# An attention accumulator stored by token rest modulo 16 instead of in token order

## The chip, the cores and the metric

The kernel runs on the 8 cores of one Trainium2 chip. Each core computes one batch element, and the cores exchange nothing. The metric is the device time of the slowest core in microseconds.

## The reference, cut to what matters

The program is one decoder layer: a SwiGLU block, a mixer, a second SwiGLU block and a final RMSNorm, on 2048 tokens of width 1024. The mixer adds two branches: a gated linear recurrence (HGRN2) and a dilated sliding-window attention, each multiplied by a gate. The change touches the attention alone:

```
ATT_GROUPS = ((128, 1), (512, 4), (2048, 16))          # (window, dilation) per head group
for g, (window, dilation) in enumerate(ATT_GROUPS):
    o, lse = _dilated_group(q, k, v, window, dilation, slopes)   # query t sees t, t-d, ..., t-window
    outs.append(o); lses.append(lse)
wts = jax.nn.softmax(jnp.stack(lses), axis=0)          # per position and head slot
y_att = jnp.einsum('gbshe,gbsh->bshe', jnp.stack(outs), wts)
merged = (jax.nn.sigmoid(gate_hg) * (y_hg @ w_branch_hg)
          + jax.nn.sigmoid(gate_att) * (y_att @ w_branch_att))
```

The combination by softmax denominators is the same as adding the unnormalised outputs and the denominators of the three groups and dividing once, and that is how the kernel does it.

## The kernel before, in words

**Stages.** First SwiGLU (to about 465 us), then the mixer: recurrence (`hg_proj`, `hg_vog`, `hg_state`), attention (`att_proj`, `att_units`, `att_fin`), `merge_a` (recurrence branch and its gate), `merge_b` (attention branch and its gate), `out_proj`; then the second SwiGLU and the final norm. TensorE changes between the streams by an order written out by hand: `ORDER_PE`, `ORDER_ACT`, `ORDER_DVE`, `ORDER_POOL` and `ORDER_SP` are strings of letters, one letter for a stream and a number for how many of its steps run next. Each engine executes its string strictly in that order (function `interleave`, L120). The strings are the same before and after the change.

**Attention units.** There are 12 of them, `k` = 0 to 11: four head pairs `hp`, and for each the dilations 16, 4 and 1 in this order. Tokens of one unit are ordered by their rest modulo the dilation. TensorE writes scores to two banks (L711), VectorE adds the bias (L1471), ScalarE takes the exponential (L1060), and TensorE multiplies it with the values (L730) into a bank of 128 x 512: 64 rows of outputs and 64 rows that all hold the denominator. A unit has 8 such banks, for x = 0 to 3 and the two heads a = 0 and 1 of the pair, and two PSUM banks are used in turn. TensorE waits on the semaphore `acc` before it reuses one.

**The accumulator** `acc` is an SBUF tile [128, 2, 2048] of float32, in token order. VectorE fills it:
- dilation 16 (L1482): a bank holds 4 rests with 128 tokens each. They are copied to every 16th element of `acc`, 64 bytes apart.
- dilation 4 (L1487): a bank holds one rest modulo 4 with 512 tokens, added to every 4th element, 16 bytes apart.
- dilation 1 (L1492): a bank holds 512 consecutive tokens, added in place.

**The end of a head pair**, `att_fin`, is done in 8 pieces `n` of 512 tokens for one head: ScalarE takes Ln of the denominator rows (L1073) and Exp of its negative (L1076) into one of three `fin` tiles, and VectorE multiplies the 64 output rows by it into `yatt` (bf16, L1502, semaphore `fy`). In `ORDER_DVE` these products are the letter `t`. The last head pair's eight products stand in the piece `A5 u A4 t3 A t2 u2 t B4 t2 B57`, where `u` is `att_units`, `A` `merge_a` (L1512), and `B` `merge_b` (L1522 and L1527 in turn).

**Who reads `yatt`.** The matmuls L778 of `merge_b`. Product number n of it waits for `fy`, for the sum of two products before it (`mBs`, from L1522), and the whole stream waits for the last product of `merge_a` (`mAm`, 32 of them, from L1512):

```
def merge_b():
    pe.wait_ge(s["mAm"], 32)
    ...
        pe.wait_ge(s["fy"], 24 + 2 * tt + 2)
```

The gate matmuls of `merge_b` are L767, those of `merge_a` L746, and the recurrence matmuls of `merge_a` are L754. Where q and k of the attention are evacuated (L1035), ScalarE reads the PSUM bank by rests, 4 or 64 bytes apart or 16 bytes apart by the dilation, and writes runs. V is evacuated by L1045, which reads its bank element after element.

Of the kernel before, what the change touches and what calls it, by code (L numbers as in the profile page):

```python
# [9 lines left out]
AF = mybir.ActivationFunctionType  # L10
ALU = mybir.AluOpType
# [140 lines left out]
def tsl(tt):  # L152
    return slice(tt * 512, (tt + 1) * 512)


def geom(g):
    d = ATT_GROUPS[g][1]
    nb = S // (128 * d)
    units = [(r, nk) for r in range(d) for nk in range(nb)]
    nq = [256 if nk + 1 < nb else 128 for (r, nk) in units]  # L160
    groups, cur, w_ = [], [], 0
    for u in range(16):
        if w_ + nq[u] > 512:
            groups.append(cur)
            cur, w_ = [], 0
        cur.append(u)
        w_ += nq[u]
    groups.append(cur)
    gof, pcol = {}, {}
    for m, grp in enumerate(groups):  # L170
        off = 0
        for u in grp:
            gof[u] = m
            pcol[u] = (m % 4) * 512 + off
            off += nq[u]
    return d, units, nq, groups, gof, pcol
# [38 lines left out]
def engine_streams(nc, st):  # L215
# [16 lines left out]
    s = {name: st.enter_context(nc.semaphore(name)) for name in SEMS}  # L232
# [16 lines left out]
    def place(name, shape, dt, off):  # L249
        size = int(np.prod(shape[1:])) * (4 if dt == F32 else 2)  # L250
        assert off + size <= nc.sbuf_top, (name, off + size - nc.sbuf_top)
        return nc.alloc_sbuf_tensor_at("s_" + name, list(shape), dt, offset=off)
# [44 lines left out]
    acc = place("acc", [128, 2, S], F32, H0 + 32768)  # L297
    tmp = [place("tmp%d" % i, [128, 512], F32, H0 + 53248 + i * 2048) for i in range(2)]
    pT = [place("pT%d" % i, [128, 2048], BF16, H0 + 57344 + i * 4096) for i in range(2)]
    fin = [place("fin0", [128, 512], F32, X0 + 63488)] + [place("fin%d" % i, [128, 512], F32, X0 + 20480 + i * 2048) for i in (1, 2)]  # L300
    y01 = place("yatt01", [128, 2, S], BF16, X0 + 55296)
    y23 = place("yatt23", [128, 2, S], BF16, X0 + 28672)
    yatt = [y01[:, 0, :], y01[:, 1, :], y23[:, 0, :], y23[:, 1, :]]
# [58 lines left out]
    def pv_bank(n):  # L362
        return 6 + n % 2 if n >= KP * 8 else 6
# [5 lines left out]
    def proj_order(k):  # L369

        if k == 0:
            return [(0, 0), (0, 1), (1, 0), (1, 1), (0, 2), (1, 2), (0, 3), (1, 3)]
        return [(s_, tt) for s_ in range(2) for tt in range(4)]

    def res_out(t, d, tt):
        L4 = 512 // d
        return t.rearrange("p (r l) -> p r l", r=d)[:, :, tt * L4:(tt + 1) * L4]
# [443 lines left out]
    def scalar_streams(act):  # L821
        h = act.h
# [240 lines left out]
        def att_fin():  # L1063
            act.wait_ge(s["hy"], 16)
            n = 0
            for hp in range(4):
                for tt in range(4):
                    for a in range(2):
                        f = fin[n % 3]
                        act.wait_ge(s["acc"], 8 * (3 * hp + 2) + 2 * tt + a + 1)  # L1070
                        if n >= 3:
                            act.wait_ge(s["fy"], n - 2)
                        h.activation(out=f[0:64, :], in_=acc[64:128, a, tsl(tt)], func=AF.Ln).then_inc(s["fa"], 1)  # L1073
                        yield
                        act.wait_ge(s["fa"], 2 * n + 1)
                        h.activation(out=f[0:64, :], in_=f[0:64, :], func=AF.Exp, scale=-1.0).then_inc(s["fa"], 1)  # L1076
                        yield
                        n += 1
# [81 lines left out]
    def vector_streams(dve):  # L1160
        h = dve.h
# [280 lines left out]
        def att_units():  # L1442
            dve.wait_ge(s["sp2"], 16)
            dve.wait_ge(s["sp3"], 16)
            npv = 0
            for k in range(12):
                hp, g, b = k // 3, 2 - k % 3, k % 2
                d, units, nq, groups, gof, pcol = geom(g)
                bsb = bias[b]
                dve.wait_ge(s["bias%d" % b], 16 * (k // 2 + 1))  # L1450
                for what, x in plan[k][0]:
                    if what == "s":
                        sn = score_no[k, x]
                        off = sum(nq[u] for u in groups[x])
                        for a in range(2):
                            base_ = bsb[:, a, 0:1]
                            ps_ = base_.ap[0][0]
                            if d == 16:
                                parts = [(0, off, bass.AP(bsb, base_.offset, [[ps_, 128], [0, off // 128], [1, 128]]), 128)]
                            elif off == 512:  # L1460
                                parts = [(0, 512, bass.AP(bsb, base_.offset, [[ps_, 128], [0, 2], [1, 256]]), 256)]
                            else:
                                parts = [(0, 256, bsb[:, a, 0:256], 0), (256, 384, bsb[:, a, 0:128], 0)]
                            if sn:
                                dve.wait_ge(s["aex"], 2 * sn - 1 + a)
                            dve.wait_ge(s["asc"], sn + 1)
                            for lo, hi, bap, i_ in parts:
                                o_ap, i_ap = tmp[a][:, lo:hi], banks[4 + a][:, lo:hi]
                                if i_:
                                    o_ap, i_ap = o_ap.rearrange("p (u i) -> p u i", i=i_), i_ap.rearrange("p (u i) -> p u i", i=i_)  # L1470
                                i = h.tensor_tensor(out=o_ap, in0=i_ap, in1=bap, op=ALU.add)  # L1471
                            i.then_inc(s["abi"], 1)
                            yield
                        continue
                    for a in range(2):
                        bank = banks[pv_bank(npv)]
                        if d == 16:
                            if hp:
                                dve.wait_ge(s["fy"], 8 * hp - 1 + a)
                            dve.wait_ge(s["apv"], npv + 1)  # L1480
                            dst = acc[:, a, :].rearrange("p (i r) -> p r i", r=16)[:, 4 * x:4 * x + 4, :]
                            h.tensor_copy(out=dst, in_=bank[:, :].rearrange("p (r i) -> p r i", r=4)).then_inc(s["acc"], 1)  # L1482
                        elif d == 4:
                            dve.wait_ge(s["acc"], 8 * k - 1 + a)
                            dve.wait_ge(s["apv"], npv + 1)
                            dst = acc[:, a, x:x + 4 * 511 + 1:4]
                            h.tensor_tensor(out=dst, in0=dst, in1=bank[:, :], op=ALU.add).then_inc(s["acc"], 1)  # L1487
                        else:
                            dve.wait_ge(s["acc"], 8 * k - 1 + a)
                            dve.wait_ge(s["apv"], npv + 1)  # L1490
                            dst = acc[:, a, tsl(x)]
                            h.tensor_tensor(out=dst, in0=dst, in1=bank[:, :], op=ALU.add).then_inc(s["acc"], 1)  # L1492
                        npv += 1
                        yield

        def att_fin():
            n = 0
            for hp in range(4):
                for tt in range(4):
                    for a in range(2):  # L1500
                        dve.wait_ge(s["fa"], 2 * n + 2)
                        h.tensor_tensor(out=yatt[hp][a * 64:(a + 1) * 64, tsl(tt)], in0=acc[0:64, a, tsl(tt)], in1=fin[n % 3][0:64, :],  # L1502
                                        op=ALU.mult).then_inc(s["fy"], 1)
                        n += 1
                        yield
# [236 lines left out]
def build_program():  # L1742
    nc = bass.Bass("TRN2", target_bir_lowering=False)
    with ExitStack() as st:
        tensor_streams, scalar_streams, vector_streams, gpsimd_streams, sync_streams, stores_landed = engine_streams(nc, st)
        with nc.Block() as block:
            @block.tensor
            def _(h):
                interleave(ORDER_PE, tensor_streams(Lane(h)))

            @block.scalar
            def _(h):
                interleave(ORDER_ACT, scalar_streams(Lane(h)))

            @block.vector
            def _(h):
                interleave(ORDER_DVE, vector_streams(Lane(h)))

            @block.gpsimd
            def _(h):  # L1760
                interleave(ORDER_POOL, gpsimd_streams(Lane(h)))

            @block.sync
            def _(h):
                sp = Lane(h)
                interleave(ORDER_SP, sync_streams(sp))
                stores_landed(sp)
    return nc
# [76 lines left out]
```

## Time and profile before

| what | us |
|---|---|
| median of 3 runs | 1586.6 (1586.14 to 1587.79) |
| the profiled execution, its own time | 1586.7 |
| its span on the slowest core (core 4) | 1585.1 |
| spans of the 8 cores | 1582.2 to 1585.1 |
| TensorE matmul busy | 1537.2 (97%) |
| VectorE busy | 1023.6 (65%) |
| ScalarE busy | 762.7 (48%) |
| first and last evacuation into `acc` start | 555.5 and 1006.7 |
| first and last product L1502 start | 704.3 and 1011.9 |

The 1.6 us between the span and the execution's own time lie before the first and after the last instruction. Engines are named PE (TensorE matmul), PEld (its weight loads), DVE (VectorE), ACT (ScalarE), POOL (GpSimd) and SP. Times in a row count from the start of the span. A busy share is an average over stages; the ends of matmuls are modelled, since they are pipelined, so two rows of matmuls can overlap.

### The profile page before, as it was taken

Reading aid. Unit: us, or ns where it says so; the run is one execution under the profiler, and the core shown is the slowest. Engines: PE = TensorE matmul, PEld = TensorE weight load, DVE = VectorE, ACT = ScalarE, POOL = GpSimd, SP = SyncE. Lnnn points to the kernel's source line nnn. Section 1 sums busy time; section 2 is a strip of 40 time slices with the busy share of each in tenths; the row PEclk is TensorE's granted clock in tenths of the full one; section 3 lists DMA queues with packets and bytes.
Section 4 is the critical chain, followed back from the end, with each engine's and each line's share of the span. In section 5 each row is a group of like instructions: output and inputs, shape, how many; then the busy total and the mean of one; then the engine's idle time right before and its main releaser. Section 6 shows DMA issues by size and latency. Waiting matters only on the chain.

```text
span 1585.1 us, 27742 instructions; the slowest of 8 cores (1582.2 to 1585.1 us)
## 1 busy us (share of the span) xinstructions
PE 1537.2 (97%) x8830; PEld 762.3 (48%) x8982; DVE 1023.6 (65%) x1651; ACT 762.7 (48%) x1336; POOL 229.4 (14%) x321
## 2 busy tenths in 40 slices
PE   6999999999999999999999999999999999999996
PEld 2444444444444655555565654444444444444443
DVE  4976656665686677745656664554687665565658
ACT  4515315225556777775666755423441541531553
POOL 4101000001351322200000000102510100000124
PEclk9999999999999999999999999999999999999998
DMA  9414314305362010132221213652051430430405
GB/s 252 72 27 67 54 15 58 49 1 85 62 197 76 15 28 2 29 54 44 38 48 30 42 22 51 121 152 67 14 80 27 64 57 0 67 54 1 67 1 213
DMA packets 29612, 95.31 MB, mean 60 GB/s; under 512 B 3232, under 2 KB 5408, under 8 KB 26912
## 3 DMA queue, kind: packets, MB, share of 16 engines
q0 software_dynamic: 23472, 65.19, 25.1%
q1 hardware_dynamic: 6000, 28.34, 5.2%
q8 instruction: 78, 1.28, 0.3%
q14 instruction: 62, 0.51, 0.1%
HBM read 133.52 MB, written 16.78 MB: 95 GB/s over the span
## 4 chain that ended last, share of the span: by engine, by line
PE 90%; DVE 4%; issue 3%; ACT 2%; DMA 1%; POOL 0%; DVEq 0%; ACTq 0%; POOLq 0%
PE bank L514 29%; PE bank L539 18%; PE bank L662 10%; PE bank L676 6%; PE bank L562 4%; PE bank L792 3%; PE bank L746 3%; PE bank L767 3%; PE bank L730 2%; PE bank L460 2%; PE bank L407 2%; PE bank L754 2%; PE bank L778 2%; PE bank L711 2%; PE bank L592 1%
## 5 line engine op out<-in xcount | busy, mean ns | idle before, releaser
L539 PE MATMUL bank<-s_actT,s_wd 128*128 128x512 bf16 (+1 forms) x1427 | 306.6, 372 | 2.7 <-DVE s_hT L1337 0.8
L1337 DVE SCALAR_TENSOR_TENSOR s_hT<-bank,s_hT 128x512 f32<-128x512 f32 (+1 forms) x264 | 173.5, 673 | 80.5 <-PE bank L539 79.3
L539 PEld LDWEIGHTS bank<-s_actT,s_wd 128*128 128x128 bf16 x1456 | 142.0, 98 | 163.6 <-issue 3.2
L662 PE MATMUL bank<-s_xnT,s_watt 128*128 128x512 bf16 x682 | 160.2, 379 | 2.2 <-issue 1.0
L514 PE MATMUL bank<-s_xnT,s_wsm 128*128 128x512 bf16 x628 | 152.5, 379 | 0.7
L514 PE MATMUL bank<-s_xnT,s_wgu 128*128 128x512 bf16 x624 | 150.7, 379 | 1.1 <-ACT bank L913 0.2
L514 PE MATMUL bank<-s_xsm,s_wgu 128*128 128x512 bf16 x629 | 150.9, 379 | 0.6
L906 ACT ACTIVATE s_ff<-bank 128x512 f32<-128x512 f32 x40 | 23.9, 596 | 235.7 <-PE bank L514 233.7
L1471 DVE TENSOR_TENSOR s_tmp<-bank,s_bias 128x512 f32<-128x512 f32 (+1 forms) x200 | 102.2, 554 | 54.0 <-PE bank L711 40.2
L1060 ACT ACTIVATE s_pT<-s_tmp 128x512 bf16<-128x512 f32 (+1 forms) x160 | 92.2, 598 | 31.6 <-DVE s_tmp L1471 30.3
L662 PEld LDWEIGHTS bank<-s_xnT,s_watt 128*128 128x128 bf16 x704 | 65.2, 98 | 75.6 <-issue 6.2
L514 PEld LDWEIGHTS bank<-s_xnT,s_wgu 128*128 128x128 bf16 x640 | 62.4, 98 | 76.3 <-issue 2.2
L514 PEld LDWEIGHTS bank<-s_xsm,s_wgu 128*128 128x128 bf16 x640 | 62.6, 98 | 75.5
L514 PEld LDWEIGHTS bank<-s_xnT,s_wsm 128*128 128x128 bf16 x640 | 62.6, 98 | 75.5
L1584 POOL DMA_DIRECT2D s_wgu<-wgu x40 | 21.3, 537 | 505.1 <-PE bank L514 451.4
L562 PE MATMUL bank<-s_xnT,s_whg 128*128 128x512 bf16 x367 | 89.8, 379 | 1.9 <-DVE s_xnT L1197 0.7
L676 PE MATMUL bank<-s_watt,s_xnT 128*128 128x128 bf16 x1408 | 86.6, 221 | 0.0
L676 PEld LDWEIGHTS bank<-s_watt,s_xnT 128*128 128x128 bf16 x1408 | 83.2, 117 | 3.4 <-issue 1.3
L514 PE MATMUL bank<-s_xsm,s_wsm 128*128 128x512 bf16 x315 | 80.7, 379 | 1.2 <-DVE bank L1218 1.0
L1218 DVE TENSOR_TENSOR bank<-s_ff,bank 128x512 f32<-128x512 f32 x40 | 27.8, 695 | 74.5 <-ACT s_ff L867 51.6
L1197 DVE SCALAR_TENSOR_TENSOR s_xnT<-s_hT,s_vecs,bank 128x512 bf16<-128x512 f32 x96 | 65.4, 742 | 8.2 <-ACT bank L850 8.1
L874 ACT ACTIVATE bank<-bank 128x512 f32<-128x512 f32 x40 | 23.4, 584 | 85.6 <-PE bank L514 79.5
(181 smaller groups left out, 2373.7 us busy)
## 6 DMA issues: line engine op xcount, KB each, us to landing
s_wgu<-wgu POOLq DMA_DIRECT2D x44, 512.0 KB, 9.1
s_wd<-wd POOLq DMA_DIRECT2D x44, 256.0 KB, 10.4
s_watt<-watt POOLq DMA_DIRECT2D x33, 256.0 KB, 4.1
hsp<-s_hT SPq DMA_DIRECT2D x4, 2048.0 KB, 12.0
s_hT<-hsp SPq DMA_DIRECT2D x4, 2048.0 KB, 11.1
s_hT<-xT POOLq DMA_DIRECT2D x6, 1024.0 KB, 24.1
outT<-s_hT SPq DMA_DIRECT2D x6, 1024.0 KB, 4.2
s_whg<-whg POOLq DMA_DIRECT2D x8, 512.0 KB, 9.8
```

The lines of the kernel that those rows point to most:

```text
L514: i = h.matmul(banks[bank][:], lhsT=w[:, kc * 128:(kc + 1) * 128], rhs=x_[:, kc, :], start=m in (3, 4) and kc == 0, stop=kc == 3, skip_gro ...
L539: i = h.matmul(banks[db][:, 0:hi - lo], lhsT=wd[f][:, jj, m * 128:(m + 1) * 128], rhs=actT[f][:, jj, tt * 512 + lo:tt * 512 + hi], start=j ...
L562: i = h.matmul(banks[bank][:], lhsT=hg_col(s_, kc, hh), rhs=xnT[:, kc, tsl(tt)], start=kc == 0, stop=kc == 7)
L662: i = h.matmul(banks[proj_bank(n)][:], lhsT=watt_of(k, s_)[:, kc * 128:(kc + 1) * 128], rhs=xnT[:, kc, tsl(tt)], start=kc == 0, stop=kc == 7)
L676: i = h.matmul(banks[proj_bank(n)][:, q4 * 128:(q4 + 1) * 128], lhsT=xnT[:, kc, t0:t0 + 127 * d + 1:d], rhs=watt_of(k, 2)[:, kc * 128:(kc ...
L746: i = h.matmul(banks[0][:], lhsT=w[:, kc * 128:(kc + 1) * 128], rhs=xnT[:, kc, tsl(tt)], start=kc == 0, stop=kc == 7)
L767: i = h.matmul(banks[n % 2][:], lhsT=w[:, kc * 128:(kc + 1) * 128], rhs=xnT[:, kc, tsl(tt)], start=kc == 0, stop=kc == 7)
L792: i = h.matmul(banks[4 + n % 2][:], lhsT=wo[dm // 4][:, (dm % 4) * 1024 + m * 128:(dm % 4) * 1024 + (m + 1) * 128], rhs=mT[:, dm, tsl(tt)] ...
L1060: h.activation(out=pT[a][:, c0:c0 + off], in_=tmp[a][:, 0:off], func=AF.Exp).then_inc(s["aex"], 1)
L1197: h.scalar_tensor_tensor(out=xnT[:, c, tsl(tt)], in0=hT[:, tt, c, :], scalar=vecs[:, gcol + c:gcol + c + 1], in1=banks[rbanks[tt % len(rba ...
L1337: h.scalar_tensor_tensor(out=x_, in0=banks[db][:, 0:hi - lo], scalar=0.5, in1=x_, op0=ALU.mult, op1=ALU.add).then_inc(s["res"], 1)
L1471: i = h.tensor_tensor(out=o_ap, in0=i_ap, in1=bap, op=ALU.add)
```

## The change

`acc` is held by the token's rest modulo 16: element r * 128 + i holds token 16 * i + r. A helper `by_rest` gives the view [p, 16 rests, 128 tokens].
- L1482 (dilation 16) copies a bank to 512 consecutive elements.
- L1487 (dilation 4) adds to four runs of 128 elements; the bank is read in four passes, elements 16 bytes apart.
- L1492 (dilation 1) adds to 16 runs of 32 elements; the bank is read in 16 passes, elements 64 bytes apart.
- L1073 (Ln) reads 16 runs of 32 elements; `fin` is then ordered by rest within its 512 tokens.
- L1502 reads 16 runs of 32 of `acc` and the whole of `fin`, and writes `yatt` in token order: bf16 elements 32 bytes apart, in 16 passes.

No instruction, wait, DMA or tile is added or taken away, and the orders are unchanged.

```diff
+    def by_rest(t, a):
+
+        return t[:, a, :].rearrange("p (r i) -> p r i", r=16)
...
-                        h.activation(out=f[0:64, :], in_=acc[64:128, a, tsl(tt)], func=AF.Ln).then_inc(s["fa"], 1)
+                        h.activation(out=f[0:64, :].rearrange("p (r i) -> p r i", r=16), in_=by_rest(acc, a)[64:128, :, 32 * tt:32 * tt + 32], func=AF.Ln).then_inc(s["fa"], 1)
...
-                            dst = acc[:, a, :].rearrange("p (i r) -> p r i", r=16)[:, 4 * x:4 * x + 4, :]
-                            h.tensor_copy(out=dst, in_=bank[:, :].rearrange("p (r i) -> p r i", r=4)).then_inc(s["acc"], 1)
+                            h.tensor_copy(out=acc[:, a, tsl(x)], in_=bank[:, :]).then_inc(s["acc"], 1)
...
-                            dst = acc[:, a, x:x + 4 * 511 + 1:4]
-                            h.tensor_tensor(out=dst, in0=dst, in1=bank[:, :], op=ALU.add).then_inc(s["acc"], 1)
+                            dst = by_rest(acc, a)[:, x:16:4, :]
+                            h.tensor_tensor(out=dst, in0=dst, in1=bank[:, :].rearrange("p (i b) -> p b i", b=4), op=ALU.add).then_inc(s["acc"], 1)
...
-                            dst = acc[:, a, tsl(x)]
-                            h.tensor_tensor(out=dst, in0=dst, in1=bank[:, :], op=ALU.add).then_inc(s["acc"], 1)
+                            dst = by_rest(acc, a)[:, :, 32 * x:32 * x + 32]
+                            h.tensor_tensor(out=dst, in0=dst, in1=bank[:, :].rearrange("p (i r) -> p r i", r=16), op=ALU.add).then_inc(s["acc"], 1)
...
-                        h.tensor_tensor(out=yatt[hp][a * 64:(a + 1) * 64, tsl(tt)], in0=acc[0:64, a, tsl(tt)], in1=fin[n % 3][0:64, :],
+                        h.tensor_tensor(out=yatt[hp][a * 64:(a + 1) * 64, tsl(tt)].rearrange("p (i r) -> p r i", r=16),
+                                        in0=by_rest(acc, a)[0:64, :, 32 * tt:32 * tt + 32], in1=fin[n % 3][0:64, :].rearrange("p (r i) -> p r i", r=16),
                                         op=ALU.mult).then_inc(s["fy"], 1)
```

## Rows read from the trace of the kernel before

**Rows 1.** The page's span and its busy times by engine

```profile
span 1585.1 us, 27742 instructions; the slowest of 8 cores (1582.2 to 1585.1 us)
PE 1537.2 (97%) x8830; PEld 762.3 (48%) x8982; DVE 1023.6 (65%) x1651; ACT 762.7 (48%) x1336; POOL 229.4 (14%) x321
```

**Rows 2.** Busy times by stretch: length, then busy (count) by engine, PEclk, DMA

```profile
528.00:960.00 432.00, 427.18 (x3648) 254.87 (x3695) 280.63 (x492) 290.81 (x513) 54.26 (x93) 1.00 0.19 32
960.00:1000.00 40.00, 38.61 (x181) 16.07 (x181) 15.91 (x27) 17.22 (x29) 2.11 (x4) 1.00 0.25 40
1000.00:1016.00 16.00, 13.86 (x68) 6.38 (x70) 10.18 (x17) 13.79 (x19) 3.72 (x7) 1.00 0.59 94
1016.00:1090.00 74.00, 73.68 (x339) 33.54 (x343) 38.52 (x56) 15.81 (x27) 1.58 (x3) 1.00 0.60 154
```

**Rows 3.** TensorE's waits from 528 to 1100 us: total, times, longest

```profile
PE bank L767 <- DVE s_mT L1512: 1.0, 1, 1.0
...
PE bank L778 <- DVE s_yatt L1502: 0.6, 1, 0.6
...
PE bank L778 <- DVE s_sA L1522: 0.3, 1, 0.3
...
PE bank L562 <- DVE s_kgk L1402: 0.2, 1, 0.2
```

**Rows 4.** VectorE's groups by form, 528 to 1100 us: busy, mean | idle before

```profile
L1487 DVE TENSOR_TENSOR s_acc<-s_acc,bank 128x512 f32<-128x512 f32 x32 | 34.4, 1101 | 13.4 <-PE bank L730 13.3
L1482 DVE COPY s_acc<-bank 128x512 f32<-128x512 f32 x32 | 32.0, 1043 | 17.7 <-PE bank L730 17.5
...
L1502 DVE TENSOR_TENSOR s_yatt<-s_acc,s_fin 64x512 bf16<-64x512 f32 x32 | 21.8, 682 | 10.2 <-ACT s_fin L1076 9.8
...
L1492 DVE TENSOR_TENSOR s_acc<-s_acc,bank 128x512 f32<-128x512 f32 x32 | 20.9, 684 | 21.6 <-PE bank L730 21.5
...
L1381 DVE CAST s_v<-bank 128x512 bf16<-128x512 f32 x2 | 1.3, 674 | 0.0
```

**Rows 5.** ScalarE's lines L1035 and L1045: duration min/median/max in ns

```profile
L1035 ACT ACTIVATE s_qR<-bank x48: 574/594/598, 461.0 to 926.2; 128x512 bf16<-128x512 f32 x48
L1045 ACT ACTIVATE s_vaug<-bank x48: 572/597/598, 522.0 to 942.2; 128x512 bf16<-128x512 f32 x48
```

**Rows 6.** Timeline of TensorE, 999 to 1013 us: start, length [idle before]

```profile
999.01 1.03 PE L754 MATMUL bank<-s_y_hg,s_wmA 128*128 128x512 bf16 x4
1001.09 1.89 PE L767 MATMUL bank<-s_xnT,s_wmB 128*128 128x512 bf16 x8 [1.05 <-DVE s_mT L1512]
...
1009.37 1.02 PE L778 MATMUL bank<-s_yatt,s_wmB 128*128 128x512 bf16 x4 [0.34 <-DVE s_sA L1522]
...
1012.77 1.02 PE L778 MATMUL bank<-s_yatt,s_wmB 128*128 128x512 bf16 x4 [0.65 <-DVE s_yatt L1502]
```

**Rows 7.** Timeline of VectorE, 998 to 1012 us, same columns

```profile
998.03 2.11 DVE L1502 TENSOR_TENSOR s_yatt<-s_acc,s_fin 64x512 bf16<-64x512 f32 x3
1000.15 0.69 DVE L1512 SCALAR_TENSOR_TENSOR s_mT<-s_sA,bank 128x512 bf16<-128x512 f32 x1
...
1006.11 1.29 DVE L1492 TENSOR_TENSOR s_acc<-s_acc,bank 128x512 f32<-128x512 f32 x2 [1.42 <-PE bank L730]
1007.72 0.69 DVE L1502 TENSOR_TENSOR s_yatt<-s_acc,s_fin 64x512 bf16<-64x512 f32 x1 [0.32 <-ACT s_fin L1076]
1008.43 0.69 DVE L1522 SCALAR_TENSOR_TENSOR s_sA<-s_sA,bank 128x512 f32<-128x512 f32 x1
...
1011.23 1.39 DVE L1502 TENSOR_TENSOR s_yatt<-s_acc,s_fin 64x512 bf16<-64x512 f32 x2
```

**Rows 8.** Timeline of ScalarE, 1005 to 1012 us, same columns

```profile
1005.87 1.08 ACT L1094 ACTIVATE s_sA<-bank 128x512 f32<-128x512 f32 x2
1006.98 0.63 ACT L1076 ACTIVATE s_fin<-s_fin 64x512 f32<-64x512 f32 x1
...
1011.02 0.63 ACT L1076 ACTIVATE s_fin<-s_fin 64x512 f32<-64x512 f32 x1
```

## The prediction

> **What bounds the kernel now.** I began with the busy times of the page: TensorE is busy for 97% of the span, VectorE for 65% [rows 1]. The change touches VectorE's work and a little of ScalarE's, so the first question is how much TensorE still stands still where that work lies. The busy times by stretch answer it [rows 2]. From 528 to 960 us TensorE is busy 427.2 of 432 us at full clock, from 960 to 1000 us 38.6 of 40, from 1016 to 1090 us 73.7 of 74. The one thin place is 1000 to 1016 us, with 13.9 of 16. VectorE in the first stretch is busy 280.6 of 432 us and otherwise waits for TensorE. So TensorE is the bound through the whole attention, except in the 16 us where the attention's last products and the start of merge_b meet.
>
> The table of TensorE's waits says the same from the other side [rows 3]. In 570 us it names VectorE for 1.0 + 0.6 + 0.3 + 0.2 = 2.1 us, and neither an evacuation into the accumulator (L1482, L1487, L1492) nor a bias addition is among the releasers. The idle time left in the first stretch, 432 - 427.2 = 4.8 us, is spread over 3648 matmuls. The three larger waits stand in the thin place, and the timelines show them one by one [rows 6, 7]: TensorE waits 1.05 us for the last product of merge_a (L1512 at 1000.15), 0.34 us for a sum (L1522 at 1008.43), and 0.65 us for the last two final products (L1502 at 1011.23).
>
> **What each instruction will cost.** All durations are means of the groups by form [rows 4].
>
> *L1482, 32 copies, 1043 ns.* They write 64 bytes apart. A conversion from a bank with everything in one run takes 674 ns (L1381), an addition in runs 684 ns. I take 684: 32 x 0.359 = 11.5 us of VectorE less. The bounds are 0 less and, were a plain copy dearer or cheaper than these neighbours, nothing far from 12 us.
>
> *L1487, 32 additions, 1101 ns.* They read and write `acc` 16 bytes apart; L1492, the same operation in runs, takes 684. After the change `acc` is touched in runs of 128, but the bank is read 16 bytes apart. No VectorE row shows such a read of PSUM. The nearest rows are ScalarE's [rows 5]: L1035 reads its bank by rests, up to 64 bytes apart (dilations 16, 4 and 1, 16 of each), and all 48 lie between 574 and 598 ns, like L1045, which reads it in one run (572 to 598). I take 684: 32 x 0.417 = 13.3 us less. Bounds: 684, and today's 1101 if the bank's stride costs what the stride in `acc` cost.
>
> *L1492, 32 additions, 684 ns.* Now the bank is read 64 bytes apart and `acc` in runs of 32. By the same rows I take 684; bounds 684 and 1101, that is 0 to 13.3 us more.
>
> *L1073, 32 Ln.* It reads runs of 128 bytes instead of one run. No cost taken; L1035, which writes runs as short, shows none [rows 5].
>
> *L1502, 32 products, 682 ns.* Now they write bf16 elements 32 bytes apart. The only row of VectorE that has just a strided write is L1482: 1043 against 684, or 0.36 us more. I take 0.36 us, so 1.04 us a product and 32 x 0.36 = 11.5 us more. Bounds: 0 (half the partitions, half the bytes) and twice it, 0.72 us, if the 2-byte write pays again.
>
> **Sum on VectorE:** -11.5 - 13.3 + 0 + 11.5 = -13.3 us busy, 1023.6 to about 1010 us.
>
> **What of it lies on the path.** The saving does not: it falls at the evacuations between 555 and 945 us, where VectorE idles for TensorE before them (17.5 and 13.3 us in rows 4) and TensorE never for them. I cost it at nothing; what hides it is TensorE's own 427 us of work in 432. Of rows 3 it could reach at most the 0.2 us before L562.
>
> The dearer final products are hidden for the first three head pairs: 24 of them from 704 us on, 24 x 0.36 = 8.6 us in all. The cover is VectorE's waiting, 151 us of the 432 [rows 2], 9.8 of them in front of these products themselves [rows 4]. If it were gone, the two PSUM banks would come free later and L730 would wait; it does not appear in rows 3 at all.
>
> The last head pair has no such cover, because its products stand ahead of instructions that TensorE already waits for. I follow the timelines with 0.36 us on each:
> 1. Three products run from 998.03 without a gap, and L1512 starts the moment they end, at 1000.15 [rows 7]. They become 3 x 0.36 = 1.08 us longer. L1512 starts at 1001.23, and TensorE's L767 starts 1.08 us later than 1001.09 [rows 6]. Everything of TensorE behind it moves by 1.08.
> 2. The next two products wait for ScalarE's Exp, and no matmul for them. The products of the values that release the two last additions come 1.08 later: additions at 1007.19, ending 1.29 later at 1008.48. ScalarE's second L1094 waits for the moved L767 and pushes Exp (1006.98) by some 0.3 us, to end at about 7.95, which is before the additions end [rows 8]. So the product of 1007.72 starts at about 1008.55, 0.83 later than before, and takes 0.36 longer. The sum L1522 behind it moves by 1.19 us, and with it the L778 of 1009.37.
> 3. The last two products then start about 1.15 us later than 1011.23, since Exp (ending 1011.65 before, some 0.3 us later now) is ready for both. They last 2 x 0.36 longer, so they end at 1012.62 + 1.15 + 0.72, and the L778 of 1012.77 starts about **1.85 us** later. From 1016 us TensorE runs at 99.6% [rows 2], so nothing gives this back.
>
> **The sum:** +1.85 us in the seam, 0 for the rest. The profiled execution took 1586.7 us, a tenth above the median of the runs shown (1586.6), so 1588.4 us over the median. That is +0.12%, which a measurement of this kernel can hardly tell from no change: it resolves about 0.2%, or 3.2 us.
>
> **The rivals.**
>
> *A. The strided bf16 write costs nothing* or next to it (64 partitions, 2 bytes). For it: it moves half the partitions and a quarter of the bytes of L1482. Against it: L1487 is as dear at 16 bytes as L1482 at 64, so the price looks like one for leaving the run. Then the seam stands as it is, the savings are hidden: 1586.6, give or take 0.5.
>
> *B. Slower: final products at double the price.* The place is the same seam. The end moves by three products in front of L1512 and two in front of the last L778, in all 5 prices (5 x 0.36 = 1.8, as above). The mechanism decides from 3.2 / 5 = 0.64 us a product, that is 1.32 us each. At the upper bound, 0.72, it is 5 x 0.72 = 3.6 us: 1590.2. For it: the written element is smaller than any strided write here. Against it: nothing in the profile shows a price above 0.42 us for 512 elements.
>
> *C. The bank's stride costs VectorE what the stride in SBUF did.* Then L1487 saves nothing and L1492 costs 0.417 us more; VectorE is busy as long as before. Hidden until the seam; there two additions end 0.83 us later, and the product behind them with them, as they and not Exp release it in step 2: 1588.4 + 0.8 = 1589.2. Against it: rows 5, though they are another engine's. The Trainium skill speaks for it: Advanced Engine Details and Errata, section Memory Cachelines, has lines of 8 bytes in PSUM and asks that every two consecutive elements be contiguous, which it states for matmuls. By that rule this case would hold; by rows 5 the forecast does.
>
> *D. Faster: evacuations hold TensorE back in small gaps that the table of waits doesn't name.* The idle 4.8 us of the first stretch would be partly theirs, and the 24.8 us saved on them would return up to some 4 us, against 1.85 lost, and more if the write is free: 1583 to 1584.5. For it: the sum is spread over short gaps. Against it: VectorE's own idle time before these lines is put to L730, not the reverse.
>
> *E. The change doesn't do what it says*, the access patterns being merged or run differently than written: no time moves, 1586.6. It is counted with A.
>
> **How the numbers follow.** Forecast 0.50, A with E 0.22, B 0.10, C 0.12, D 0.06. The predicted time is that of the forecast. The range takes A with 0.5 us of spread, the forecast, C, and B's upper bound: 1585.8 to 1590.2, and leaves out D and what lies above B. Slower by over 0.2% is above 1589.8: B and the upper edge of C, 0.12. Faster by over 0.2% is below 1583.4: part of D and what I don't see, 0.06. Within: 0.82.
>
> **What would show it.** L1482 and L1487 near 0.68 us, L1492 unchanged, L1502 near 1.04, VectorE's total near 1010 us. No L730 or L711 waiting for VectorE; the waits of L767 for L1512 near 2.1 us and of the last L778 about 0.7 us longer; the start of that L778 near 1014.6. L1502 below 0.75 us would be A, above 1.3 B; L1492 near 1.1 would be C. The forecast is wrong if the span falls by over 3 us, or if TensorE's idle time from 528 to 960 us changes by more than 1 us.

## The result and the profile after

The changed kernel takes 1643.6 us, the median of 4 runs, against 1586.6: the ratio is 1.035 with a 95% interval of 1.033 to 1.037. It is slower by 57 us, where 1588.4 was forecast in a range up to 1590.2. One of the four (1680 us) lost clock on a whole die; such executions occur with most kernels here, the one before too, and are left out of every ratio.

The first lines of the page, of the slowest core:

```profile
span 1641.8 us, 27742 instructions; the slowest of 8 cores (1609.2 to 1641.8 us)
PE 1572.6 (96%) x8830; PEld 771.1 (47%) x8982; DVE 1056.2 (64%) x1651; ACT 764.1 (47%) x1336; POOL 229.5 (14%) x321
```

VectorE is busy 32.6 us more, not 13.3 us less [rows 1]. Its touched lines show why (durations are min/median/max in ns, then the first and last start):

```profile
L1485 DVE COPY s_acc<-bank x32: 678/682/693, 555.0 to 930.5; 128x512 f32<-128x512 f32 x32
L1490 DVE TENSOR_TENSOR s_acc<-s_acc,bank x32: 670/681/689, 628.4 to 959.3; 128x512 f32<-128x512 f32 x32
L1495 DVE TENSOR_TENSOR s_acc<-s_acc,bank x32: 677/682/690, 679.5 to 1028.6; 128x512 f32<-128x512 f32 x32
L1077 ACT ACTIVATE s_fin<-s_acc x32: 627/630/635, 686.5 to 1031.5; 64x512 f32<-64x512 f32 x32
L1505 DVE TENSOR_TENSOR s_yatt<-s_acc,s_fin x32: 2285/2329/2540, 703.4 to 1036.8; 64x512 bf16<-64x512 f32 x32
```

Copies and both additions take 0.68 us, each as forecast, though the additions now read their bank 16 or 64 bytes apart. The final product takes 2.33 us, not 1.04: 75.5 us for 32 of them against 21.8 [rows 4].

Where it hurts stands in TensorE's waits (total, times, longest), of a core that kept its clock (core 4, span 1609.2 us), from 528 to 1100 us:

```profile
PE bank L771 <- DVE s_mT L1516: 5.7, 1, 5.7
PE bank L666 <- ACT s_qR L1039: 4.0, 3, 2.6
PE bank L782 <- DVE s_yatt L1505: 3.9, 1, 3.9
PE bank L680 <- ACT s_vaug L1049: 2.7, 2, 1.4
PE bank L666 <- ACT s_vaug L1049: 2.4, 1, 2.4
PE bank L715 <- DVE s_tmp L1475: 2.3, 3, 1.4
PE bank L782 <- DVE s_sA L1526: 1.7, 1, 1.7
```

The three seam waits of [rows 3] grew from 1.9 to 11.3 us. And there is a second place, where rows 3 had almost nothing: 11.4 us for L666, L680 and L715 in the first three head pairs. Some of it is booked on ScalarE, whose Ln (L1077) now waits in its queue for a product to free its `fin` tile (9.3 us in 9 waits on the slowest core), with the evacuations of q, k and v behind it.

The seam on TensorE's timeline (slowest core) shows more than the waits:

```profile
1014.40 1.03 PE L758 MATMUL bank<-s_y_hg,s_wmA 128*128 128x512 bf16 x4
1021.16 3.57 PE L771 MATMUL bank<-s_xnT,s_wmB 128*128 128x512 bf16 x8 [5.74 <-DVE s_mT L1516]
...
1025.57 1.89 PE L771 MATMUL bank<-s_xnT,s_wmB 128*128 128x512 bf16 x7
...
1032.59 1.02 PE L782 MATMUL bank<-s_yatt,s_wmB 128*128 128x512 bf16 x4 [1.67 <-DVE s_sA L1526]
...
1039.22 1.86 PE L782 MATMUL bank<-s_yatt,s_wmB 128*128 128x512 bf16 x4 [3.87 <-DVE s_yatt L1505]
```

After the wait of 5.74 us the eight matmuls of L771 take 3.57 us, and later 1.89: for some microseconds behind a long wait TensorE runs at the lower of its two clock levels, 1.2 instead of 2.4 GHz. That is a cost of its own on every core; behind the wait of 1.67 us it does not appear (four L782 in 1.02 us). On four of the eight cores the clock then stays low for much longer. These are stretches of the slowest core and of core 4 (length, busy times, then the granted clock, DMA share and GB/s), first core 0:

```profile
1040.00:1060.00 20.00, 19.86 (x77) 8.40 (x78) 9.46 (x14) 3.59 (x6) 2.27 (x5) 0.83 0.95 196
...
1160.00:1200.00 40.00, 39.64 (x150) 16.59 (x153) 23.12 (x35) 14.84 (x23) 15.70 (x14) 0.81 0.09 14
1200.00:1240.00 40.00, 39.84 (x176) 17.70 (x177) 32.27 (x44) 17.72 (x28) 8.15 (x12) 0.95 0.52 78
```

and core 4:

```profile
1040.00:1060.00 20.00, 20.00 (x95) 9.03 (x93) 10.07 (x15) 4.78 (x8) 0.53 (x1) 1.00 0.89 206
```

On core 0 the granted clock stays at 0.81 to 0.83 until about 1210 us, with TensorE busy 99% of the time: 77 matmuls in 20 us instead of 95. From 1062 to 1074 us it is 0.81 in every 2 us, a steady value between the two levels, so it may have another cause than the fall right behind a wait. The cores stand in two groups:

```profile
core 0: 1641.8 us, clock 0.973
core 1: 1641.3 us, clock 0.974
core 2: 1613.1 us, clock 0.992
...
core 4: 1609.2 us, clock 0.993
```

So the loss has three parts. Against 1583 to 1585 us before, core 4 is 24 to 26 us longer: TensorE's named waits grew by 20 us (from 3.8 to 24.0, all lines from 528 to 1100 us summed), and the rest, about 4 us, I put down to the lower clock right behind them. Core 0 is 32.6 us longer still; its mean clock is 0.020 below core 4's, and 0.020 x 1642 = 33 us. The metric takes the slowest core, so all of it counts.

### The profile page after: what moved, and what is told of

The parts are those of the page before. It is cut to its first block, busy times and chain, and to the rows that moved or that the text cites. A ratio compares the mean times of both kernels' runs of the same rounds, so it can differ in the third digit from the quotient of the medians.

```text
span 1641.8 us, 27742 instructions; the slowest of 8 cores (1609.2 to 1641.8 us)
## 1 busy us (share of the span) xinstructions
PE 1572.6 (96%) x8830; PEld 771.1 (47%) x8982; DVE 1056.2 (64%) x1651; ACT 764.1 (47%) x1336; POOL 229.5 (14%) x321
## 4 chain that ended last, share of the span: by engine, by line
PE 87%; DVE 6%; issue 4%; ACT 1%; DMA 1%; POOL 0%; DVEq 0%; ACTq 0%; POOLq 0%
PE bank L518 27%; PE bank L543 17%; PE bank L666 9%; PE bank L680 5%; PE bank L566 5%; PE bank L796 4%; PE bank L771 4%; PE bank L750 3%; PE bank L734 2%; PE bank L782 2%; PE bank L464 2%; PE bank L411 2%; PE bank L758 2%; DVE s_yatt L1505 2%; PE bank L715 1%
## 5 line engine op out<-in xcount | busy, mean ns | idle before, releaser
L666 PE MATMUL bank<-s_xnT,s_watt 128*128 128x512 bf16 x682 | 162.8, 383 | 8.8 <-ACT s_qR L1039 4.0
L666 PEld LDWEIGHTS bank<-s_xnT,s_watt 128*128 128x128 bf16 x704 | 65.5, 98 | 83.5 <-issue 15.4
L518 PEld LDWEIGHTS bank<-s_xnT,s_wsm 128*128 128x128 bf16 x640 | 62.6, 98 | 75.5
L518 PEld LDWEIGHTS bank<-s_xsm,s_wgu 128*128 128x128 bf16 x640 | 62.6, 98 | 75.5
L680 PE MATMUL bank<-s_watt,s_xnT 128*128 128x128 bf16 x1408 | 87.1, 221 | 3.2 <-ACT s_vaug L1049 2.7
L680 PEld LDWEIGHTS bank<-s_watt,s_xnT 128*128 128x128 bf16 x1408 | 83.3, 117 | 6.9 <-issue 4.8
L771 PE MATMUL bank<-s_xnT,s_wmB 128*128 128x512 bf16 x250 | 72.0, 436 | 6.2 <-DVE s_mT L1516 5.7
L1505 DVE TENSOR_TENSOR s_yatt<-s_acc,s_fin 64x512 bf16<-64x512 f32 x32 | 75.5, 2358 | 0.8
```

The costliest lines, as they stand in the source:

```text
L518: i = h.matmul(banks[bank][:], lhsT=w[:, kc * 128:(kc + 1) * 128], rhs=x_[:, kc, :], start=m in (3, 4) and kc == 0, stop=kc == 3, skip_gro ...
L666: i = h.matmul(banks[proj_bank(n)][:], lhsT=watt_of(k, s_)[:, kc * 128:(kc + 1) * 128], rhs=xnT[:, kc, tsl(tt)], start=kc == 0, stop=kc == 7)
L680: i = h.matmul(banks[proj_bank(n)][:, q4 * 128:(q4 + 1) * 128], lhsT=xnT[:, kc, t0:t0 + 127 * d + 1:d], rhs=watt_of(k, 2)[:, kc * 128:(kc ...
L771: i = h.matmul(banks[n % 2][:], lhsT=w[:, kc * 128:(kc + 1) * 128], rhs=xnT[:, kc, tsl(tt)], start=kc == 0, stop=kc == 7)
L1505: h.tensor_tensor(out=yatt[hp][a * 64:(a + 1) * 64, tsl(tt)].rearrange("p (i r) -> p r i", r=16), in0=by_rest(acc, a)[0:64, :, 32 * tt:32 ...
```

## The experiments

Twelve kernels ran in three groups, each on another chip: a1, a2, a3 and c1; then a4, b1, b2 and p1; then b3, c2, d1 and r1. On the first chip the kernel before itself lost clock on one die (median 1603.2 us), on the second as well (1599.4), on the third not (1587.1). Each kernel is therefore read against the kernel before on its own chip, and directly by its cores that kept their clock ("kept cores"), which are comparable over chips: 1582 to 1585 us before, 1609 to 1619 after.

**a1: the changed kernel, products in runs.**

```diff
-  out=yatt[hp][...].rearrange("p (i r) -> p r i", r=16)
+  out=yatt[hp][...].rearrange("p (r i) -> p r i", r=16)
```

> The changed kernel, but the final products write their 512 results in one run, by rest (the reordering to token order is left out, so that the attention's output is permuted within each 512 tokens). Theory 1 (the strided bf16 write of the final products is the whole loss): products 0.68 us, VectorE about 999 us busy, time 1586.6 us within 0.2%, clock 0.996 on all cores. Theory 2 (the strided reads of PSUM or of the accumulator also cost, by contention): still above 1590 us.

Measured: 1603.3 us against 1603.2 before; kept cores 1582.4 to 1583.9 us. Products take 682 ns, VectorE is busy 1001 us, and the seam's waits are the old ones (1.1, 0.6 and 0.3 us). The whole loss goes with the strided write of the product. And 22.5 us less VectorE work give TensorE nothing.

**a2: the kernel before, with only the products changed.**

```diff
+  y_ = yatt[hp][a * 64:(a + 1) * 64, tsl(tt)].rearrange("p (i r) -> p r i", r=16)
-  h.tensor_tensor(out=yatt[hp][a * 64:(a + 1) * 64, tsl(tt)], ...
+  h.tensor_tensor(out=y_, ...
```

> The kernel before, with the accumulator in token order; only the final products write to elements 32 bytes apart (output permuted within each 512 tokens). Theory 1: products 2.33 us and the same loss as the whole change, 1640 us within 5 us; what the faster copies and additions of the change save is hidden, so this kernel is at most 5 us slower than the changed one. Theory 2: clearly faster than the changed kernel, under 1625 us.

Measured: ratio to before 1.019 (1.016 to 1.022), 1637.0 us; kept cores 1611.6 to 1619.0 us, as those of the change, and the same 5.7, 3.9 and 1.7 us in the seam. Theory 1 holds. The ratio is below the change's 1.035 because the third part of the loss is missing: either die loses some 30 us against the kernel before on this chip (kept cores as above, the other die from about 1600 us to between 1629 and 1635), and no core stays at 0.81. All eight cores have the wait of 5.7 us, and yet their granted clock from 1040 to 1200 us is 0.96 to 0.99. Here it is core 0:

```profile
1040.00:1200.00 160.00, 156.13 (x711) 70.04 (x710) 92.56 (x133) 51.97 (x82) 36.16 (x35) 0.98 0.33 85
```

So the long wait alone is not enough to bring the lasting fall.

**c1: contiguous products, repeated to the same time.**

```diff
+  for again in range(2):
+      h.tensor_tensor(out=y_, in0=acc[...], in1=fin[n % 3][0:64, :], op=ALU.mult).then_inc(s["extra"], 1)
+      h.wait_ge(s["extra"], 2 * n + again + 1)
   h.tensor_tensor(out=y_, in0=acc[...], in1=fin[n % 3][0:64, :], op=ALU.mult).then_inc(s["fy"], 1)
```

> The kernel before, in which each final product is issued three times in one run, one after the other (3 x 0.68 us and two short waits, about 2.3 us, the time of one strided product). Theory 1 (only the time on VectorE's queue counts): 1640 us within 5 us, as the changed kernel. Theory 3 (strided writes also hold up the others' accesses to SBUF): clearly below it, and the durations of ScalarE's and TensorE's work in the changed kernel longer than here.

Measured: 1.019 (1.017 to 1.021), kept cores 1610.4 to 1613.4 us, and waits in the seam of 5.7, 3.8 and 1.6 us:

```profile
PE bank L767 <- DVE s_mT L1516: 5.7, 1, 5.7
PE bank L778 <- DVE s_yatt L1506: 3.8, 1, 3.8
PE bank L662 <- ACT s_qR L1035: 3.4, 3, 2.2
```

With not one strided write the kept cores lose the same, within some 3 us. For this part of the loss the time on VectorE's queue is what counts, and no disturbance of other engines' accesses is needed. The lasting fall of the clock appears in neither a2 nor c1, so this pair says nothing about that part.

**a3 and a4: the strided write in the last head pair, or in the first three.**

```diff
-  y_.rearrange("p (i r) -> p r i", r=16)
+  y_.rearrange("p (i r) -> p r i", r=16) if hp == 3 else y_.rearrange("p (r i) -> p r i", r=16)    # a4: hp < 3
```

> The changed kernel, with the strided write in the last head pair only; the first three pairs write in one run (their part of the output is permuted). Theory 1a (the seam between merge_a and merge_b is where most is lost, directly and by the clock that falls after it): TensorE waits there grow by 9.2 us (from 2.0 to 11.3), and the clock after it falls as in the changed kernel, so 1596 plus up to 30 us, about 1625. Theory 1b (the clock falls for all the stalls together): no fall of the clock, 1596 us.

> The changed kernel, with the strided write in the first three head pairs only; the last pair writes in one run (its part of the output is permuted). If the losses add, this kernel has what is missing from the last pair alone: cores that keep their clock at 1610 - 1597 + 1583 = 1596 us, with TensorE waiting for evacuations of q, k and v (L666, L680) and for bias additions (L715) but not at the seam. If the seam alone were the loss, 1583 us on those cores.

Measured: a3 1618.7 us against 1603.2, kept cores 1595.3 to 1598.7; the seam's waits are 5.7, 3.9 and 1.7 us, as forecast. a4 1.011 (1.009 to 1.013), kept cores 1597.4 to 1603.9; waits of L666 for ScalarE 6.5 us, L680 2.7, L715 2.4, and the old waits in the seam. With 12 to 15 us and 14 to 20 us over 1583.5 the two halves add up to the change's 26 to 33. a3 has no lasting fall either (1.00 and 0.99 from 1040 to 1200 us), but it does not choose between theories 1a and 1b, since a2, with all the stalls, shows none on that chip.

**c2: the product at twice its time.**

```diff
+  h.tensor_tensor(out=y_, ..., op=ALU.mult).then_inc(s["extra"], 1)
+  h.wait_ge(s["extra"], n + 1)
   h.tensor_tensor(out=y_, ..., op=ALU.mult).then_inc(s["fy"], 1)
```

> The kernel before with each final product issued twice, in one run (about 1.45 us with the wait between them, 0.78 us more than before). By the prediction's arithmetic for the seam (five prices in front of matmuls), TensorE's waits for L767 and L778 grow from 2.0 us to 2.0 + 5 x 0.78 = 5.9 us. If the first three head pairs hide 0.78 us each, no wait for q, k and v evacuations appears, and the cores that keep their clock take 1583 + 4 = 1587 us, with what the clock takes after the waits up to 1590. If the cover ends below this price, waits of L662 and L676 for ScalarE of over 2 us in all appear.

Measured: 1.005 (1.003 to 1.007), 1595.5 us; cores from 1589.1 to 1593.2, none with a lasting fall of the clock.

```profile
PE bank L767 <- DVE s_mT L1515: 3.3, 1, 3.3
PE bank L778 <- DVE s_yatt L1505: 2.2, 1, 2.2
...
PE bank L778 <- DVE s_sA L1525: 0.8, 1, 0.8
PE bank L662 <- ACT s_qR L1035: 0.8, 2, 0.6
```

The seam waits 6.3 us, where five prices of 0.78 gave 5.9. All eight cores have the wait of 3.3 us; behind it the eight matmuls of L767 take 1.89 us on four of them and 2.81 to 3.57 on the other four, so a wait of one length is followed by either level. At this price the cover of the first three pairs nearly holds: 1.4 us of waits (L662 0.8, L711 0.4, L676 0.2). The cores are up to 3 us above the 1590 expected at most; their mean clocks, 0.993 to 0.997, leave room for that.

**p1: what a write costs by distance and type.** 26 forms behind the kernel's end, in one execution, each three times and each waiting for the one before it, as in

```
do(h.tensor_tensor(out=spread(HF[16], 16, 64), in0=runs(src, 16, 64), in1=runs(srcb, 16, 64), op=mu))
# spread(t, r, rows) = t[0:rows, :].rearrange("p (i r) -> p r i", r=r);  runs: "p (r i) -> p r i"
```

> The kernel before, and behind its last instructions 18 forms of VectorE, then 7 of ScalarE and 3 of GpSimd, each three times and each waiting for the one before it, on tiles of 512 elements filled with ones (they add some 120 us and change no output). They write in one run or to elements 4 to 64 bytes apart, in bf16 or float32. Theory A (a write below 4 bytes away from its neighbour pays, whatever the distance): bf16 2.3 us at all distances from 4 bytes on, float32 0.68 at 8 bytes and at most 1.1 at 64. Theory B (the distance pays, the type does not): bf16 and float32 alike at equal distances, 2.3 us only from 32 bytes on; float32 at 64 bytes then contradicts the 1.04 us of the copies before, unless having two operands costs. Theory C (64 of 128 partitions or two operands make it dear): bf16 at 32 bytes on 128 partitions, or as a copy, well below 2.3 us. ScalarE and GpSimd: unknown, ScalarE expected at 0.6 to 1.1 us.

The number behind `xcount |` is the busy time, then the mean in ns. In the names, `half` is bf16 and `wide` float32; `bya` to `byf` are 1, 2, 4, 8, 16 and 32 elements apart:

```profile
L340 DVE TENSOR_TENSOR s_p_half_bya<-s_p_src,s_p_srcb 64x512 bf16<-64x512 f32 x3 | 2.0, 683 | 0.3
L341 DVE TENSOR_TENSOR s_p_half_byb<-s_p_src,s_p_srcb 64x512 bf16<-64x512 f32 x3 | 2.2, 720 | 0.3
L342 DVE TENSOR_TENSOR s_p_half_byc<-s_p_src,s_p_srcb 64x512 bf16<-64x512 f32 x3 | 3.9, 1287 | 0.3
L343 DVE TENSOR_TENSOR s_p_half_byd<-s_p_src,s_p_srcb 64x512 bf16<-64x512 f32 x3 | 7.2, 2416 | 0.3
L344 DVE TENSOR_TENSOR s_p_half_bye<-s_p_src,s_p_srcb 64x512 bf16<-64x512 f32 x3 | 6.9, 2292 | 0.3
...
L347 DVE TENSOR_TENSOR s_p_wide_byb<-s_p_src,s_p_srcb 64x512 f32<-64x512 f32 x3 | 2.1, 685 | 0.3
L348 DVE TENSOR_TENSOR s_p_wide_byc<-s_p_src,s_p_srcb 64x512 f32<-64x512 f32 x3 | 3.2, 1056 | 0.3
L350 DVE TENSOR_TENSOR s_p_wide_bye<-s_p_src,s_p_srcb 64x512 f32<-64x512 f32 x3 | 3.0, 1014 | 0.3
L351 DVE TENSOR_TENSOR s_p_e_a<-s_p_src,s_p_srcb 128x512 bf16<-128x512 f32 x3 | 6.9, 2299 | 0.3
L352 DVE CAST s_p_e_b<-s_p_src 128x512 bf16<-128x512 f32 x3 | 3.7, 1240 | 0.3
L353 DVE TENSOR_TENSOR s_p_e_c<-s_p_src,s_p_srcb 64x512 bf16<-64x512 f32 x3 | 3.1, 1021 | 0.3
L355 DVE TENSOR_TENSOR s_p_e_e<-bank,s_p_srcb 64x512 bf16<-64x512 f32 x3 | 2.0, 683 | 0.3
```

Neither A nor B holds as written: both the distance and the type count. Up to 4 bytes a bf16 write is nearly free, at 8 bytes it costs 0.6 us for 512 elements and from 16 bytes on 1.6 to 1.7; float32 is free at 8 bytes and costs 0.33 to 0.39 from 16 bytes on. Beyond 16 bytes the distance changes little. The partitions do not matter (L351). As a copy with one operand the same bf16 write takes 1240 ns (L352; the last instruction, a copy in one run, 427), so C is right that far. Reading both operands from SBUF 64 bytes apart costs 0.34 us (L353), one operand from PSUM nothing (L355). ScalarE and GpSimd pay too (in one run they take 629 and 1255 ns):

```profile
L365 ACT ACTIVATE s_p_half_bye<-s_p_src 64x512 bf16<-64x512 f32 x3 | 7.0, 2343 | 0.3
...
L367 ACT ACTIVATE s_p_wide_bye<-s_p_src 64x512 f32<-64x512 f32 x3 | 3.2, 1059 | 0.3
```

```profile
L376 POOL TENSOR_TENSOR s_p_half_bye<-s_p_src,s_p_srcb 64x512 bf16<-64x512 f32 x3 | 7.0, 2337 | 0.4
```

Three engines with different work meet at 2.3 us, which suggests that the write to SBUF sets the time. But VectorE's copy makes the same write in 1240 ns, so the write alone does not, and what does is open. The Trainium skill, in Advanced Engine Details and Errata, section Memory Cachelines, gives SBUF lines of 16 bytes and says that two hits on a line are needed to hide the access. For float32 the probe agrees: free at two elements a line, 1.5 times at one. For bf16 writes it does not suffice: two a line cost 1.9 times already, and one a line 3.4 to 3.5 times.

**b1, b2 and b3: three other places to restore the token order**, with nothing left out: VectorE reads merge_b's bank, the product and Ln read the accumulator, or TensorE reads `yatt`.

```diff
b1  h.scalar_tensor_tensor(out=s_, in0=s_, scalar=1.0,
-      in1=banks[2 + n % 2][:], ...
+      in1=banks[2 + n % 2][:].rearrange("p (r i) -> p i r", r=16), ...
b2  h.tensor_tensor(out=yatt[hp][...].rearrange("p (i r) -> p i r", r=16),
+      in0=by_rest(acc, a)[0:64, :, 32 * tt:32 * tt + 32].rearrange("p r i -> p i r"), ...
b3  h.matmul(...,
-      rhs=yatt[c][:, tsl(tt)], ...
+      rhs=yatt[c][:, tsl(tt)].rearrange("p (r i) -> p i r", r=16), ...
```

> The changed kernel, with the final products written in one run by rest, and the token order restored one step later: the bank of merge_b's attention matmul is then by rest too, and the sum L1527 reads it 128 bytes apart while its other operand and its output stay in runs. The output is the reference's. Theory 1: reading PSUM at a stride costs VectorE nothing (L1490 and L1495 of the changed kernel took 0.68 us), so the sum stays at 0.69 us, VectorE is about 24 us less busy than in the kernel before, and the time is that of the kernel before within 0.2%. Rival: at 128 bytes the read costs 0.4 us or more; 32 sums, each in front of a matmul at a 2.6 us beat of which VectorE uses 1.4, still fit, and only the first seam loses up to 1 us.

> The changed kernel with the same reordering in the final product and in Ln, but on the reading side: both read the accumulator 512 bytes apart and write in one run. The output is the reference's. If reads from SBUF are as cheap as the strided read of L1487 (1.10 us for read and write together, 1.04 for a write alone), the product takes 0.7 to 0.8 us and the time is that of the kernel before within 0.2%. If the strided read is as dear as the bf16 write, 2.3 us and the loss of the changed kernel.

> The changed kernel with the final products written in one run by rest, and the token order restored by TensorE: the 128 matmuls L782 of merge_b read their moving operand 64 bytes apart. The output is the reference's. If such reads are free for TensorE, 216 ns between matmuls as before, and the time of the kernel before within 0.2%. If they cost what the strided weight loads L676 cost (113 ns against 98), about 128 x 0.03 = 4 us more. If they cost as a DVE or ScalarE read from SBUF at 64 bytes does (1.00 to 1.06 us against 0.68 or 0.63 for 512, 1.5 to 1.7 times), 128 x 0.11 to 0.15 = 14 to 19 us more.

Measured: b1 ratio 0.9997 (0.9987 to 1.0007), VectorE busy 1000.5 us, and the sum, which reads its bank 128 bytes apart, as fast as before:

```profile
L1528 DVE SCALAR_TENSOR_TENSOR s_sA<-s_sA,bank 128x512 f32<-128x512 f32 x32 | 22.0, 687 | 29.9 <-PE bank L782 27.5 <-ACT s_sA L1098 2.4
```

It is a repaired change: it keeps the saving on VectorE, costs nothing, and gains nothing. b2 1.009 (1.008 to 1.010), kept cores 1594.7 to 1596.3: the product takes 1049 ns and Ln 1099, so the expected 0.7 to 0.8 us was wrong, and +0.37 and +0.47 us cost 12 us or a little more in all. b3 1.072 (1.071 to 1.074), kept cores 1667 to 1669:

```profile
L782 PE MATMUL bank<-s_yatt,s_wmB x128: 1016/1033/1043, 1002.9 to 1174.4; 128*128 128x512 bf16 x128
```

A matmul that reads its moving operand 64 bytes apart lasts 1.03 us, where it lasted 0.38. The spans give (1668 - 1583) / 128 = 0.66 us lost on each. All three expectations for it were far too low. And the other six cores take 1691 to 1699 us: their clock falls, too, though the longest wait of the seam is 1.0 us there. It looks different from the change's steady 0.81, as it goes up and down between 0.67 and 0.83 from one 10 us to the next. Core 4:

```profile
1040.00:1100.00 60.00, 60.00 (x107) 14.59 (x106) 12.42 (x18) 5.37 (x9) 1.06 (x2) 0.74 0.17 48
```

A long wait is thus not needed for a core to lose clock over 60 us and more.

**d1 and r1: one step of VectorE's order, and the change again.** In `ORDER_DVE`:

```diff
-A5 u A4 t3 A t2 u2 t B4 t2 B57
+A5 u A5 t5 u2 t B4 t2 B57
```

> The changed kernel as it is, beside the other three and the kernel before on one chip. On cores that keep their clock it takes 1610 us, as in the first measurement (before: 1583), whatever the chip; how many cores lose clock besides is the chip's part. If the 27 us were of the first chip alone, this would show another difference.

> The changed kernel with one step of VectorE's order moved: the last product of merge_a (L1516) runs before the three final products instead of behind them. If the wait of 5.7 us is lost for good, 4.6 us come back. If, as I expect, the eight final products on VectorE's queue set the end of the seam and not this wait, the first wait falls to about 1.1 us, the next matmul L782 waits 1 to 2 us for its products instead, and only the 2.4 us come back in which VectorE idled for TensorE before the two last additions: cores that keep their clock at 1607 to 1608 us instead of 1610, or a little less if fewer matmuls run at the lower clock.

Measured: r1 1644.7 us, ratio 1.036 (1.033 to 1.038), kept cores 1615.7 to 1617.2 and the others 1639.0 to 1642.1; the first result repeats beside a kernel before of 1587.1 us. d1 1616.4 us, ratio 1.019 (1.017 to 1.020): 28 us faster than r1 by one moved step, where 2.4 us were expected. Its waits in the seam (core 1):

```profile
1014.51 1.89 PE L771 MATMUL bank<-s_xnT,s_wmB 128*128 128x512 bf16 x8 [1.05 <-DVE s_mT L1516]
1018.95 1.17 PE L782 MATMUL bank<-s_yatt,s_wmB 128*128 128x512 bf16 x4 [2.55 <-DVE s_yatt L1505]
...
1030.34 1.86 PE L782 MATMUL bank<-s_yatt,s_wmB 128*128 128x512 bf16 x4 [3.49 <-DVE s_sA L1526]
...
1036.99 1.87 PE L782 MATMUL bank<-s_yatt,s_wmB 128*128 128x512 bf16 x4 [2.44 <-DVE s_yatt L1505]
```

The waits sum to 9.5 us instead of 11.3, spread over four; the second is 2.55 us where 1 to 2 were expected. On average over its executions a kept core takes 1612 us, in r1 1614, which is about the direct gain expected. It does not come before the last wait: from the last L758 to the last L782 that waits, TensorE takes 24.5 us, in the changed kernel 24.4 to 25.0 (before: 13.8). All eight cores are kept cores now, at 1608.9 to 1614.6 us. From 1040 to 1200 us, r1 on core 4 and d1 on core 1:

```profile
1040.00:1200.00 160.00, 160.00 (x611) 66.31 (x610) 72.74 (x107) 41.34 (x67) 29.59 (x29) 0.81 0.31 79
1040.00:1200.00 160.00, 160.00 (x743) 72.50 (x742) 94.62 (x139) 53.25 (x84) 36.70 (x37) 1.00 0.35 89
```

In r1 two or four cores fell in each of the executions at 1642 to 1645 us, in d1 none in four. So the lasting fall hangs on the order of VectorE's steps here. That it is by the wait of 5.7 us, which d1 takes away, is not shown: the four cores of r1 that kept their clock have the same wait, and so have all cores of a2, c1 and a3.

## Why the prediction was wrong, step by step

- **That TensorE is the bound and that savings on VectorE are worth nothing** held. a1 and b1 take 23 us off VectorE's busy time and change the total by less than 0.1%. With that, rival D is out.
- **L1482, L1487 and L1492** held within 3 ns: medians of 682, 681 and 682, where 684 was taken. The rows of ScalarE were the right neighbours for a PSUM read, and rival C did not happen: VectorE reads PSUM 16, 64 and 128 bytes apart for nothing (681 to 687 ns). The rule for PSUM lines in the Trainium skill, Advanced Engine Details and Errata, section Memory Cachelines, is stated for matmuls, and these reads do not follow it.
- **The step that failed is the price of L1502.** "I take 0.36 us", with an upper bound of 0.72, was a float32 copy's price put on a bf16 product. It measured 1.65 to 1.68 us. The bound was set by doubling, which no row supported; the text noted that the 2-byte write might pay again and then stopped at one doubling. p1 shows both halves of the mistake: float32 at 64 bytes costs 0.33 us, bf16 1.6. Rival B had the mechanism and the seam, and the wrong upper end.
- **The arithmetic of the seam** held for the waits. Five prices in front of matmuls: at 0.78 us it gave 5.9 us of waits and c2 measured 6.3; at 1.65 it gives 2.0 + 8.3 = 10.3 and the change shows 11.3. The seam itself became 11 us longer (13.8 us before, 24.4 to 25.0 after, see d1), where five prices are 8.3: the prediction has no term for the matmuls at the lower clock behind a wait.
- **"24 of them ... hidden"** fell with the price. At 0.78 us more the cover lets 1.4 us through (c2), at 1.65 about 11 us of waits, and 14 to 20 us of time (a4). The prediction summed the idle time over 432 us; what covers a group of three products is only the idle time next to it, and behind ScalarE's Ln stand evacuations that TensorE waits for.
- **The clock was not in the prediction at all.** Behind the longer waits matmuls mostly run at the lower level, about 4 us in total on a kept core. And in each execution of the change some cores run for about 150 us at 0.81, which is about 30 us of the metric. Why they do is open: d1 shows that it hangs on the order at the seam, a2 that the long wait is not enough. At an extra 0.78 us a product, twice the forecast's 0.36, it did not appear: in c2, with a wait of 3.3 us, no core fell for long.
- **A slip in the range.** 1586.6 less the 0.5 us of rival A is 1586.1, not 1585.8. Nothing hangs on it.

## What to carry to other kernels

Price a strided access by engine side, memory and element size together: a bf16 write that leaves its neighbours is no float32 write at half the bytes, it is nearly five times as dear in extra time (1.61 against 0.33 us for 512). If an order must be restored, do it where VectorE or ScalarE reads PSUM, not in a write to SBUF and not in a matmul's moving operand. And where TensorE is the bound, count more than the waits that an edit causes: read the granted clock of every core behind them. Here it cost 4 us on cores that recovered and over 30 on cores that did not, against 20 us of waits.

## What the runs showed of the hardware that was not expected

- 512 elements written by VectorE: bf16 683, 720, 1287, 2416, 2292 and 2373 ns at 2, 4, 8, 16, 32 and 64 bytes; float32 683, 685, 1056, 1075 and 1014 ns at 4, 8, 16, 32 and 64 bytes. ScalarE takes 2343 ns and GpSimd 2337 for bf16 at 32 bytes.
- A 128x512 matmul whose moving operand is read 64 bytes apart: 1033 ns against 379.
- In the changed kernel four of eight cores ran at a steady granted clock of 0.81 for about 150 us behind the seam, and so did four in r1; with one step of VectorE's order moved, none did. The wait of 5.7 us alone does not bring it: all eight cores have it in each of these traces, and all of a2, c1 and a3 have it without the fall. Which cores fall differs from run to run. On two chips cores of one die lost clock without any such wait (the kernel before at 1599 to 1603 us), and in b3 six cores fell with no wait above 1.0 us. What decides it is open; the chip, and what the other cores do at the same moment, were not separated.
